# A two-layer decoder step: x tiles on the sync queue, weights behind the second tile, and whole pooling groups

## The edit

The four x tiles of the first group are all loaded on the sync queue. The first v weight load waits until tile 1 has landed, and the other loads of the GpSimd queue stand behind it. The bias rows (`g_bc`) are loaded later, on the GpSimd queue, and their preparation on VectorE moves from the start of the first item to behind its a_gate projections. VectorE instead of ScalarE scales tile 2. The first item's pooling projections are computed group by group, as in the other items.

```diff
-        def load_win(l, cb):
+        def load_win(l, cb, deps=()):
...
-                wdma(win[l][:, cb // 512, ks, :], src[:, ks, :], wbufs(l, cb, ks.start, ks.stop), f"w{l}_{cb}_{j}")
+                wdma(win[l][:, cb // 512, ks, :], src[:, ks, :], wbufs(l, cb, ks.start, ks.stop), f"w{l}_{cb}_{j}", deps if j == 0 else ())
...
-        load_tile(0)
-        for t in range(1, 4):
-            load_tile(t, eng=POOL)
-        ldma(g_bc[:, 0:258], bsr_d[:, :], buf("bsf"))
-        load_win(0, C_V)
+        x_ops = [load_tile(t) for t in range(4)]
+        load_win(0, C_V, deps=[x_ops[1]])
         ldma(vg_bc[:, 0, :], vng_d[0], buf("vg_bc0"), eng=POOL)
         load_win(0, C_AIN)
         load_win(0, C_AGATE)
         load_wpool(0)
         load_win(0, C_BGATE)
+        ldma(g_bc[:, 0:258], bsr_d[:, :], buf("bsf"), eng=POOL)
...
-            if i < 2:
+            if i < 3:
                 S.emit(DVE, lambda h: h.tensor_scalar(out=hb[:, i % NHB, :], in0=xa, scalar1=rsx[:, c:c + 1], scalar2=None,
...
-                hk["pre"] = [prep_bias]
+                hk["ag"] = [prep_bias]
                 hk["bg"] = [lambda: prep_ws(0), load_second]
...
-                at("pre")
...
-            banks = [None] * 4
-            last = HALVES
-            if n == 0:
-                banks = [proj_fm(l, C_AIN + g * 128, parts=((0, 4),)) for g in range(4)]
-                last = ((4, 8),)
             for g in range(4):
-                pf, pfb = proj_fm(l, C_AIN + g * 128, banks[g], last)
+                pf, pfb = proj_fm(l, C_AIN + g * 128)
```

## What the kernel has to compute

```python
h = rmsnorm(x, norm_g)                                # x: (2048, 1024) per core
proj = h @ w_in                                       # 1024 -> 2560: a_in | a_gate | u | v | b_gate, 512 each
a_out = (group_linear(trailing_mean(a_in, 2/4/8/16) - a_in) * pool_scale) * silu(a_gate)
vn = rmsnorm(v, v_norm_g)                             # per head of 128
b_out = u * (tril(w_s) @ vn + b_s) * silu(b_gate)     # in chunks of 128 positions
x = x + concat(a_out, b_out) @ w_out                  # 1024 -> 1024
# after layer 2: y = rmsnorm(x, final_norm_g)
```

## The kernel as it stood

| | before |
|---|---|
| median of 3 runs | 462.12 us (461.82 to 463.88) |
| profiled execution: its time / its span | 462.98 / 461.4 us |
| spans of the 8 cores | 457.8 to 461.4 us |
| TensorE matmul busy | 428.8 us (93%) |
| VectorE busy | 302.7 us (66%) |
| ScalarE busy | 176.8 us (38%) |
| GpSimd busy | 142.6 us (31%) |
| software DMA queue (GpSimd) | 20.45 MB |
| TensorE's share of the chain that ended last | 76% |

### One profiled run, no edit

The page is one execution under the profiler, slowest core; times in us unless marked ns, Lnnn a source line. Parts: engine busy times, 40 slices in busy tenths (PEclk is TensorE's granted clock), DMA queues, the critical chain, the costliest instruction groups (busy, mean ns, idle before and its releaser), DMA issues.

```text
span 461.4 us, 7787 instructions; the slowest of 8 cores (457.8 to 461.4 us)
## 1 busy us (share of the span) xinstructions
PE 428.8 (93%) x2364; PEld 195.5 (42%) x2364; DVE 302.7 (66%) x647; ACT 176.8 (38%) x296; POOL 142.6 (31%) x241
## 2 busy tenths in 40 slices
PE   3679999999999989999999999999999999999990
PEld 1334445444444434444434444444444444444440
DVE  1654746667975587866487666776656654877665
ACT  3425243382025803348033750037302651334054
POOL 8345011610044642651037263082004310371000
PEclk9989999999999999999999999999999999999997
DMA  7999999970429632720546004000040004220013
GB/s 199 176 171 180 214 256 188 172 139 19 77 45 168 104 63 80 224 98 2 70 153 225 12 4 94 2 28 4 2 92 2 1 1 90 93 112 8 1 47 136
DMA packets 35833, 43.28 MB, mean 94 GB/s; under 512 B 27256, under 2 KB 27888, under 8 KB 34224
## 3 DMA queue, kind: packets, MB, share of 16 engines
q0 software_dynamic: 4288, 20.45, 23.6%
q1 hardware_dynamic: 5296, 14.88, 10.1%
q10 hardware_dynamic: 26208, 7.45, 8.3%
HBM read 42.19 MB, written 10.09 MB: 113 GB/s over the span
## 4 chain that ended last, share of the span: by engine, by line
PE 76%; DVE 8%; ACT 6%; issue 5%; DMA 2%; POOL 1%; ACTq 0%; DVEq 0%; POOLq 0%
PE pF L543 51%; PE pF L1069 20%; DMA xg<-x 2%; DVE mix L1024 2%; PE pF L1005 1%; PE pF L1042 1%; ACT vscr L832 1%; DVE xg L1075 1%; DVE hT L532 1%; DVE vn_sb L644 1%; ACT vscr L488 1%; DVE mix L1046 1%; DVE ss L632 1%; PE pF L573 1%; PE pT L510 1%
## 5 line engine op out<-in xcount | busy, mean ns | idle before, releaser
L543 PE MATMUL pF<-hT,win 128*128 128x512 bf16 x1024 | 232.8, 381 | 3.5 <-DVE vn_sb L644 2.5
L543 PEld LDWEIGHTS pF<-hT,win 128*128 128x128 bf16 x1024 | 99.1, 98 | 120.6 <-issue 7.8
L1069 PE MATMUL pF<-wout,mix 128*128 128x512 bf16 x512 | 114.5, 379 | 1.7 <-DVE mix L1024 1.6
L1069 PEld LDWEIGHTS pF<-wout,mix 128*128 128x128 bf16 x512 | 48.8, 98 | 62.4 <-issue 5.9
L1075 DVE TENSOR_TENSOR xg<-pF,xg 128x512 f32<-128x512 f32 x64 | 44.1, 690 | 32.6 <-PE pF L1069 31.3
L543 PE MATMUL pF<-win,hT 128*128 128x512 bf16 x256 | 57.2, 379 | 2.6 <-DVE hT L532 1.6
L500 ACT ACTIVATE hb<-xg,ssx 128x1024 bf16<-128x1024 f32 x28 | 32.0, 1145 | 71.6 <-PE pF L1069 57.7
L488 ACT ACTIVATE vscr<-xg 128x1024 bf16<-128x1024 f32 x40 | 42.2, 1056 | 38.2 <-DVE xg L1075 26.4
L451 POOL TENSOR_SCALAR ssx<-ssx 128x1 f32<-128x1 f32 (+3 forms) x24 | 11.0, 457 | 139.9 <-ACT vscr L488 131.9
L629 ACT ACTIVATE vscr<-pF 128x512 f32<-128x512 f32 x32 | 19.1, 597 | 75.9 <-PE pF L543 56.3
L451 POOL TENSOR_SCALAR ss<-ss 128x4 f32<-128x4 f32 (+1 forms) x34 | 10.4, 307 | 103.0 <-DVE ss L632 102.4
(11 more groups left out here) (112 smaller groups left out, 334.2 us busy)
## 6 DMA issues: line engine op xcount, KB each, us to landing
win<-win_h POOLq DMA_DIRECT2D x8, 1024.0 KB, 44.1
y<-xg SPq DMA_DIRECT2D x12, 512.0 KB, 3.3
xg<-x SPq DMA_DIRECT2D x9, 512.0 KB, 5.5
wout<-wout_h POOLq DMA_DIRECT2D x4, 1024.0 KB, 32.6
xg<-x POOLq DMA_DIRECT2D x7, 512.0 KB, 46.5
win<-win_h POOLq DMA_DIRECT2D x4, 256.0 KB, 12.9
win<-win_h POOLq DMA_DIRECT2D x2, 512.0 KB, 19.7
y<-hT SPq DMA_DIRECT2D x4, 256.0 KB, 2.1
```

The lines of the kernel that those rows point to most:

```text
L543: r = h.matmul(out=out_ap, lhsT=lhsT(k), rhs=rhs(k), start=(k == 0), stop=(k == 7))
L1069: r = h.matmul(out=pf[:, :], lhsT=mix[:, k, i * 128:(i + 1) * 128], rhs=wout[l][:, hf, k, :], start=(k == 0), stop=(k == 7))
```

## On the chip

About level: a run takes 0.5% more time than it did.

| | before | after |
|---|---|---|
| median of 4 runs each | 462.44 us (461.82 to 463.88) | 465.14 us (464.81 to 465.45) |
| ratio to before | | 1.005, 95% interval 1.0029 to 1.007 |
| profiled run: spans of cores 0 to 7 | 459.1, 460.0, 459.4, 458.5, 458.4, 461.4, 459.8, 457.8 us | 463.4, 458.6, 463.0, 460.0, 459.5, 463.1, 462.0, 458.3 us |
| matmul busy on the slowest core | 428.8 us | 426.2 us |

The change makes the kernel about 2.7 us slower. The slowest core was core 5 before and is core 0 after. In the profiled run four cores (0, 2, 5, 6) end at 462.0 to 463.4 us and the other four at 458.3 to 460.0 us; before, all but one ended at 460.0 us or earlier.

The account below looks back on a forecast made before the run. TensorE works without pause mid-kernel; in the first 40 us it waits for inputs and free banks. From 462.1 us, a 5.5 us gain less 3.0 us given back made 459.6 us, between 457.6 and 462.6.

Parts of the forecast that it names:

- Their stream ends no earlier: Start of kernel: same bytes, weights issued some 5 us later, so TensorE meets unlanded weights; about 3 us given back.
- a gain of 5.5 us: First 40 us: last x tile ready about 3 us earlier, plus bank waits of 2.52 us shrinking to almost nothing.
- strongest way to the other side: Value and pooling weights land 4 us or more late, gain lost, clock falls: 464 us; slower by over 0.5% had 0.11.
- the four tiles alone make tile 1 come 1.5 us earlier: Kernel start: four x tiles alone through the DMA engines should bring tile 1 about 1.5 us earlier.
- the last tile is ready 3 us earlier: Before the value matmuls: earlier tile 1 and 1.15 us out of ScalarE's order make it about 3 us earlier.
- whole pooling groups take away 2.5 us of waits for banks: First pooling: 16 matmuls, not 8, ahead of the first wanted bank shrink waits of 2.52 us to almost nothing.
- the moved bias preparation hardly costs the end: Bias preparation moved behind the pooling work should cost VectorE's slack, but hardly the end; no size given.

## Review

### Why the prediction was wrong

**Main cause.** The kernel is 2.7 us slower (ratio 1.005) because the weights are held back until the second x tile has landed, and by then little is left for the DMA engines to move. On the slowest core that tile landed at about 9.8 us and the weights were issued from 10.40, with about 0.2 of the 2.1 MB of x still to come. The DMA share fell to 0.40 and 0.11 in the next two stretches of 2 us, where it was 1.01 and 1.11 before: 3.2 us of engine time lost, with the share of the third stretch (0.87). TensorE then waited 6.2 us for weights, where it had waited for none, in place of 2.5 us for banks. The same kernel with one index changed shows it: held back until the first tile only, it took 461.4 us, ratio 0.9957 to the kernel before, and the a_gate weights landed 3.5 us earlier.

**"Their stream ends no earlier", so 3 us are given back.** This is the step that failed. The prediction saw that the weights would be issued some 5 us later, but it gave the late stream 3 us of a gain of 5.5 us, with nothing for DMA engines that stand empty. Issued 7 us later on the slowest core, the stream ended later: the two halves of the first output weights landed at about 63.8 us in the mean, not 60.6, and the waits for weights (6.2 us) alone were more than the whole gain. With the gain as predicted, the term would have had to be 8.2 us (5.5 + 2.7). The prediction's own strongest way to the other side, late weights and a lower clock behind the waits at 464 us, is close to what happened; it had got part of a chance of 0.11.

**Predicted: the four tiles alone make tile 1 come 1.5 us earlier.** Too much by more than half. In the mean over the cores tile 1 was squared at 8.8 us, where it was 9.3 before: 0.6 us earlier. The cores fall into two groups of four. On the early ones (7.74 to 8.36 us) the weights were issued so soon that their first packets moved at 10.0 to 10.5 us, before the last packets of x (10.6 to 11.5 us); the DMA share from 10 to 12 us stayed at 0.81 to 0.95, and these cores ended at 458.3 to 460.0 us. On the late ones (9.16 to 9.88 us) the first packets of the weights moved at 12.0 to 13.6 us, after the last of x (11.9 to 12.5 us). The time is that of the slowest core, so the late four set it; a mean over the cores would have misled.

**Predicted: the last tile is ready 3 us earlier.** Not where it counts. On the early cores the last copy into hT ended at 17.4 to 17.9 us, some 2 us before the mean of the kernel before (19.5, between 18.2 and 20.4). On the late ones it ended at 19.8 to 22.5 us: the value matmuls stand ahead of the last transposes in TensorE's order, and when the weights are late they hold up the transposes as well.

**Predicted: whole pooling groups take away 2.5 us of waits for banks.** The mechanism was right and its size nearly so: alone, in the kernel before, this part brought the time to 461.1 us (ratio 0.9954, about 2 us). With the hold it brings nothing: with the halves put back the kernel took 464.9 us (ratio 1.0042, against 1.005 with the whole change). TensorE reaches late weights sooner and waits for them instead.

**Predicted: the moved bias preparation hardly costs the end.** Right for the slowest core of the change, where TensorE was late: from the first pooling matrix product to the end core 0 took 413.6 us before and 413.9 after. With the weights not held back at all, TensorE waited 2.5 us on each of the eight cores for the pooling scales, which VectorE did only after the bias preparation.

**Not holding the weights at all is no cure, and the late x tiles are not shown to be the reason.** With no hold the kernel took 467.1 us (ratio 1.0084). No wait for weights was left. Tile 3 of x was squared at 16.5 us on the slowest core and not at 12.8, so the loads of x and of the weights do slow each other. But the first pooling product started at 47.3 us there, and at 47.8 us on the slowest core before; the time was lost behind it, in the wait for the pooling scales and, on three cores, in slow matmuls after it: 2.7 to 4.3 us by core. Whether the kernel without a hold, and with the bias preparation in its old place, would be faster than before stays open: no run tried it.

### What to carry to other kernels

When loads are held back to let others go first, the DMA engines must have enough bytes in flight to cover the time from the release to the first byte of what was held; read the DMA share in stretches of 2 us around the release, on each core. Of tiles issued back to back on one queue, the later ones follow closely (here the last packet of the four moved 2 to 4 us after the second tile had landed), so a wait on the second can be nearly a wait on all. Where a stage is bound by a stream of loads, an order of the matmuls that asks for its weights sooner gains only if the stream itself does not start later. And a change of several parts can hide the cost of one: work moved into VectorE's slack cost next to nothing while TensorE waited for weights, and 2.5 us of waiting where it did not.

### What the runs showed of the hardware

- **From the issue of the weights to their bytes.** On the slowest core with the hold on tile 1, GpSimd began to issue the weights at 10.40 us, yet the core moved 6 GB/s from 12 to 14 us; the first packet of the weights moved at about 13.6 us, and the first matmul that needed the first piece began at 18.07. The Trainium skill, "DMA: Bandwidth & Descriptors", section "Specifications", gives about 1 us to the first byte on this path; here it took 3.2 us from the start of the issue, on the other late cores 2.3 to 3.0 us and on the early ones 1.6 to 1.8 us, so the traces do not agree, for four loads issued back to back. Why it took longer on the late cores is open.
- **One core of each neighbouring pair gets its tiles first.** With the hold on tile 1 the late cores were 0, 2, 5 and 6; with the pooling halves put back they were 1, 2, 5 and 7; each time exactly one of (0, 1), (2, 3), (4, 5), (6, 7). Tile 1 was squared 1.1 to 2.7 us later on the late core of a pair. Which one is late changes from run to run: in all four runs of the changed kernel the spans of the two cores of a pair lie 2.3 to 6.9 us apart, and the late ones are not always the same. The Trainium skill, "HBM Reference", section "Specifications (TRN2)", says that the two cores of a pair share the bandwidth of their memory; the traces fit that, and show that the share at the start is not even. That the memory is the cause was not tried.
